# Row maxima moved into the samples' dots, attention weights scaled head by head, and one and a half value blocks moved behind the scores

## What was changed

The query tiles go into the ring ahead of the third value block, and the third and fourth value blocks follow each other, so the value tiles 2 and 3 take the slots of these two blocks, and key tiles 6 and 7 those of the first two query tiles. The value tiles are issued in a new order: tile 2 behind tile 4. TensorE does the first half of the third value block ahead of the query projection and the second half behind the scores. The samples' queries are turned inside a product, behind its third step. VectorE takes the row maxima of heads 0 to 2 inside and right behind the third head's dots. ScalarE takes exponents and weights head by head, and copies the third value block between them. TensorE turns the samples' dots ahead of the second head's values, and ScalarE takes the samples' exponents ahead of the copy of the second head's output.

```diff
--- before.py
+++ after.py
@@ -65,16 +65,16 @@
 EARLY_PAIRS = 4
 
 
-FRONT = [("in", 8), ("k", 4), ("va", 2), ("out", 4), ("vb", 1), ("q", 4), ("vd", 1), ("kc", 8), ("vc", 8), ("o", 4)]
-VALUE_COLS = {"va": 0, "vb": 2, "vd": 3}
-VC_ORDER = [0, 1, 2, 4, 5, 6, 7, 3]
+FRONT = [("in", 8), ("k", 4), ("va", 2), ("out", 4), ("q", 4), ("vb", 2), ("kc", 8), ("vc", 8), ("o", 4)]
+VALUE_COLS = {"va": 0, "vb": 2}
+VC_ORDER = [0, 1, 4, 2, 5, 6, 7, 3]
 START = {}
 _n = HEADROOM
 for _kind, _count in FRONT:
     START[_kind] = _n
     _n += _count
 MOE0 = _n
-KV_ENTRY = [START["k"] + _i for _i in range(4)] + [START["va"], START["va"] + 1, START["vb"], START["vd"]]
+KV_ENTRY = [START["k"] + _i for _i in range(4)] + [START[_k] + _i for _k in ("va", "vb") for _i in range(2)]
 KV_BANK = [6, 7, 6, 7, 6, 5, 6, 7]
 assert MOE0 % RING == 0
 HEAD_SLOTS = W_SLOTS // 2
@@ -633,7 +633,6 @@
                 act.activation(sq[:, k, :], xT[:, k, :], ACT.Square).then_inc(S["x_squared"], 1)
             root(1)
 
-            keep_kv(6, kvtok)
             for o in range(KD):
                 wait_tile(act, "q", "q_done", o)
                 act.activation(qT[:, o, :], ps[o % 4][:, 0:TOK], ACT.Copy, scale=HD ** -0.5).then_inc(S["q_kept"], 1)
@@ -648,19 +647,29 @@
                     act.dma_start(qrow[32 * h:32 * h + 1, :],
                                   qs[0:NB, HD * h:HD * h + HD]).then_inc(S["qrow_loaded"], 16)
 
-            for h in range(H):
+            def exponent(h):
                 act.wait_ge(S["mx_ready"], h + 1)
-                if h == 0:
-                    act.wait_ge(S["dots_done"], 1)
                 for t in range(2):
                     act.activation(pm[:, h, t, :], ps[h][:, NMEM * t:NMEM * t + NMEM], ACT.Exp,
                                    bias=mxn[:, 2 * h + t:2 * h + t + 1],
                                    accum_out=rs[:, 2 * h + t:2 * h + t + 1]).then_inc(S["p_exp"], 1)
-            for h in range(H):
+
+            def weights(h):
                 act.wait_ge(S["rs_ready"], h + 1)
                 for t in range(2):
                     m = act.activation(pm[:, h, t, :], pm[:, h, t, :], ACT.Copy, scale=rs[:, 2 * h + t:2 * h + t + 1])
                 m.then_inc(S["p_scaled"], 1)
+
+            act.wait_ge(S["dots_done"], 1)
+            exponent(0)
+            exponent(1)
+            weights(0)
+            exponent(2)
+            weights(1)
+            keep_kv(6, kvtok)
+            exponent(3)
+            weights(2)
+            weights(3)
             keep_kv(7, kvtok)
             act.wait_ge(S["kv_kept"], 8)
             act.dma_start(outs["mem_v"][0, 0].rearrange("(t p) h d -> p t (h d)", p=P), kvtok).then_inc(S["kv_stored"], 16)
@@ -674,10 +683,9 @@
                                ACT.Copy).then_inc(S["pv_kept"], 1)
 
             keep_head(0)
-            keep_head(1)
-
             act.wait_ge(S["s_chain"], 2)
             act.activation(psS[0:32, :], ps[6][0:32, 0:256], ACT.Exp, bias=smx[0:32, :], accum_out=ssum[0:32, :]).then_inc(S["s_chain"], 1)
+            keep_head(1)
             keep_head(2)
             act.wait_ge(S["s_chain"], 6)
             act.activation(psT, ps[7][:, 0:64].rearrange("p (m c) -> p m c", m=2), ACT.Copy).then_inc(S["s_chain"], 1)
@@ -1017,20 +1025,21 @@
                     elif b == NB - 1:
                         last.then_inc(S["dots_done"], 1)
 
-            for h in range(3):
-                dots(h, range(NB))
+            dots(0, range(NB))
+            dots(1, range(NB))
+            dots(2, range(0, 4))
             largest(0)
+            dots(2, range(4, 8))
             largest(1)
+            largest(2)
             dots(3, range(0, 2))
-            largest(2)
             over_sum(0)
             over_sum(1)
-            dots(3, range(2, 4))
             largest(3)
+            dots(3, range(2, 5))
             over_sum(2)
-            dots(3, range(4, 6))
+            dots(3, range(5, 8))
             over_sum(3)
-            dots(3, range(6, 8))
             dve.wait_ge(S["s_chain"], 1)
             dve.tensor_reduce(smx[0:32, :], ps[6][0:32, 0:256], AX.X, ALU.max, negate=True).then_inc(S["s_chain"], 1)
             dve.wait_ge(S["s_chain"], 3)
@@ -1308,7 +1317,7 @@
                                   start=True, stop=True)
                 m.then_inc(S["freed"], HEADROOM)
 
-            def project(kind, done, src, bank_free, first_wait, skip=0, after=lambda o: None):
+            def project(kind, done, src, bank_free, first_wait, skip=0, between=lambda o: None):
 
                 count = dict(FRONT)[kind]
                 for i in range(count):
@@ -1329,8 +1338,9 @@
                             m = pe.matmul(ps[o % 4][:, 0:TOK], wslot(n)[:, k, half * P:(half + 1) * P],
                                           (xn if o < 4 else sq)[:, k, :] if kind == "in" else src(k),
                                           start=(k == 0), stop=(k == KD - 1))
+                            if k == 2:
+                                between(o)
                         m.then_inc(S["freed" if half else done], 1)
-                        after(o)
 
             def in_free(o):
                 if 4 <= o < 8:
@@ -1420,7 +1430,7 @@
             norm_sum(1)
 
             pe.wait_ge(S["rows_kept"], 1)
-            kv(6)
+            kv(6, (0,))
 
             def q_free(o):
                 if o < 4:
@@ -1446,11 +1456,12 @@
                 m.then_inc(S["score_done"], 1)
 
             project("q", "q_done", lambda k: xn[:, k, :], q_free, lambda k: pe.wait_ge(S["xn_ready"], KD + k + 1),
-                    after=lambda o: turn_query(o // 2 - 1) if o in (2, 4, 6) else None)
+                    between=lambda o: turn_query(o // 2 - 1) if o in (2, 4, 6) else None)
             scores(0)
             turn_query(3)
             for h in range(1, H):
                 scores(h)
+            kv(6, (1,))
             pe.wait_ge(S["qs_kept"], H)
             kv(7)
             for h in range(H):
@@ -1475,12 +1486,12 @@
 
 
             values(0)
-            values(1)
             pe.wait_ge(S["kc_freed"], NB)
             pe.wait_ge(S["pt_kept"], H)
             for t in range(2):
                 m = pe.transpose(ps[6][0:32, P * t:P * t + P], sT[:, t, :], ident[:, :])
             m.then_inc(S["s_chain"], 1)
+            values(1)
             values(2)
             pe.wait_ge(S["s_chain"], 5)
             for t in range(2):
```

## The computation

```python
def cross_attention(xn, k, v, w_q, w_o):
    B, T, _ = xn.shape
    q = (xn @ w_q).reshape(B, T, XA_HEADS, XA_HEAD_DIM)
    s = jnp.einsum('bthd,bmhd->bhtm', q, k.astype(q.dtype)).astype(jnp.float32) * (XA_HEAD_DIM ** -0.5)
    p = jax.nn.softmax(s, axis=-1).astype(v.dtype)
    o = jnp.einsum('bhtm,bmhd->bthd', p, v).reshape(B, T, D_MODEL).astype(xn.dtype)
    return o @ w_o
```

## Where the time went without the edit

| | us |
|---|---|
| median of three runs | 1243.07 (1242.21 to 1243.45) |
| the profiled execution, its time | 1241.76 |
| its span | 1240.2 |
| TensorE busy | 1154.8 (93%) |
| VectorE busy | 336.4 (27%) |
| ScalarE busy | 181.7 (15%) |
| GpSimd busy | 45.3 (4%) |
| DMA, mean | 369 GB/s |

### Profiler output for the unedited kernel

The page is one execution under the profiler, slowest core; times in us unless marked ns, Lnnn a source line. Parts: engine busy times, 40 slices in busy tenths (PEclk is TensorE's granted clock), DMA queues, the critical chain, the costliest instruction groups (busy, mean ns, idle before and its releaser), DMA issues.

```text
span 1240.2 us, 14301 instructions
## 1 busy us (share of the span) xinstructions
PE 1154.8 (93%) x5512; PEld 565.0 (46%) x5512; DVE 336.4 (27%) x814; ACT 181.7 (15%) x355; POOL 45.3 (4%) x87
## 2 busy tenths in 40 slices
PE   8999999898999999999989898989898989999896
PEld 6887888587343343334333342323232323333322
DVE  3795527315212212021212121120202121212113
ACT  3114211403010110111010101101010101010102
POOL 4000003000000000000000000000000000000000
PEclk9999999888899999999999999999999999999999
DMA  9389334993999999999999999999999999999993
GB/s 301 101 271 305 109 133 136 347 426 131 370 430 426 428 426 428 426 429 428 427 429 426 429 427 428 428 427 428 427 428 427 429 426 429 426 429 428 426 429 149
DMA packets 65624, 457.43 MB, mean 369 GB/s; under 512 B 5515, under 2 KB 34435, under 8 KB 40885
## 3 DMA queue, kind: packets, MB, share of 16 engines
q1 hardware_dynamic: 62576, 452.00, 88.7%
q10 hardware_dynamic: 1165, 3.04, 0.6%
q0 software_dynamic: 1856, 2.02, 0.6%
HBM read 453.71 MB, written 3.81 MB: 369 GB/s over the span
## 4 chain that ended last, share of the span: by engine, by line
DMA 49%; PE 44%; DVE 4%; ACT 1%; issue 1%; ACTq 0%; SPq 0%; POOL 0%; DVEq 0%; POOLq 0%
DMA ring<-in_w_e 47%; PE ps L1620 17%; PE ps L1329 10%; PE ps L1639 5%; PE ps L1349 3%; DVE ring L1013 2%; DMA ring<-in_cache_mem_v 1%; PE ps L1596 1%; PE ps L1587 1%; PE ps L1541 1%; PE ps L1276 1%; PE ps L1500 1%; PE ps L1265 1%; PE ps L1532 1%; PE ps L1629 0%
## 5 line engine op out<-in xcount | busy, mean ns | idle before, releaser
L1620 PE MATMUL ps<-ring,mixed 128*64 128x512 f32 x1536 | 346.8, 596 | 39.5 <-DMA ring<-in_w_e 38.4
L1639 PE MATMUL ps<-ring,mixed 128*64 128x512 f32 x1024 | 228.8, 600 | 0.7 <-issue 0.7
L1620 PEld LDWEIGHTS ps<-ring,mixed 128*64 128x64 f32 x1536 | 105.1, 137 | 265.4 <-issue 182.0
L1170 DVE TENSOR_SCALAR mixed<-ps 128x512 f32<-128x512 f32 x32 | 22.1, 691 | 590.7 <-PE ps L1620 590.7
L1639 PEld LDWEIGHTS ps<-ring,mixed 128*64 128x64 f32 x1024 | 71.5, 138 | 156.0 <-issue 143.8
L736 ACT ACTIVATE mixed<-mixed 128x512 f32<-128x512 f32 x32 | 20.2, 630 | 521.6 <-DVE mixed L1170 521.6
L1596 PEld LDWEIGHTS ps<-mixed 128*128 128x128 f32 x512 | 64.2, 200 | 25.8 <-issue 24.3
L1596 PE MATMUL ps<-mixed 128*128 128x128 f32 x512 | 70.1, 292 | 1.3 <-ACT rstd L718 1.3
L746 ACT ACTIVATE mixed<-ps 64x512 f32<-64x512 f32 x64 | 37.8, 591 | 228.4 <-PE ps L1639 228.0
L1620 PE MATMUL ps<-mixed 128*64 128x512 f32 x256 | 58.2, 596 | 9.5 <-DMA mixed<-in_w_e 9.5
L1157 DVE SCALAR_TENSOR_TENSOR mixed<-mixed,gates 128x1024 f32<-128x1024 f32 x15 | 19.3, 1285 | 153.2 <-ACT mixed L746 153.2
(11 more groups left out here) (303 smaller groups left out, 777.1 us busy)
## 6 DMA issues: line engine op xcount, KB each, us to landing
ring<-in_w_e SPq DMA_DIRECT2D x160, 2048.0 KB, 23.4
low<-in_w_e SPq DMA_DIRECT2D x15, 2048.0 KB, 27.7
mixed<-in_w_e SPq DMA_DIRECT2D x15, 2048.0 KB, 32.0
ring<-in_w_in SPq DMA_DIRECT2D x8, 1024.0 KB, 15.6
ring<-in_cache_mem_k SPq DMA_DIRECT2D x8, 1024.0 KB, 4.8
ring<-in_cache_mem_v SPq DMA_DIRECT2D x8, 1024.0 KB, 5.8
ring<-in_w_k SPq DMA_DIRECT2D x4, 1024.0 KB, 8.7
ring<-in_w_v SPq DMA_DIRECT2D x4, 1024.0 KB, 12.6
```

The lines of the kernel that those rows point to most:

```text
L1170: dve.tensor_scalar(g1, ps[0][:, :], LIMIT, None, ALU.min).then_inc(S["g_clamped"], 1)
L1620: m = pe.matmul(ps[gu][CAP * i:CAP * i + CAP, :], xeT[:, k, CAP * e2:CAP * e2 + CAP], w[:, D * gu + 512 * i:D * gu + 512 * i + 512], start ...
L1639: m = pe.matmul(ps[3][CAP * i:CAP * i + CAP, :], hTv[:, k % 4, CAP * (k // 4):CAP * (k // 4) + CAP], ring[:, s, D * (k % 2) + 512 * i:D * ...
```

## Measured

Change in run time: +0.23%.

The changed kernel takes 1244.12 us (median of 17 runs, 1242.35 to 1245.47) where the kernel before, on the same chips, takes 1240.99 (17 runs, 1238.72 to 1243.98). The ratio is 1.0023, 95% interval [1.0015, 1.0032]: slower by 2.9 us, just clear of noise. The profiled execution has a span of 1241.6 us, 1.4 above the one of before.

The account below looks back on a forecast made before the run. The expert weights' stream bounds the kernel, its start set by a chain through the last value tile's transfer. Landing -0.1 and clock +2.3 sum to +2.2 us: 1245.3 us from the median 1243.07, range 1240.6 to 1247.2.

Parts of the forecast that it names:

- The first dot: VectorE's first dot moves from 192.92 to 189.66 us, with the last key tile's landing hidden by 1.3 us.
- The key slots: First key slot release on VectorE at 215.3 us, 2.65 us earlier, with a third maximum of 0.6 us in front.
- the bound of 0.6 us: Most that VectorE's first maximum could save if it ran free beside a GpSimd broadcast; the forecast took nothing saved.
- The landing: Last value tile's transfer: key slots 2.65 us earlier, one more tile queued costs 2.55 us; lands 0.1 us earlier.
- The clock: TensorE's empty wait before the samples' values lowers the granted clock; costs 2.3 us, bounds 0 and 3.4.
- Rival (a): TensorE's clock stays up or recovers before the samples' values: -0.1 us, 1243.0 us; chance 0.21.
- What follows: Last head's values, picking and output projection behind the samples' values: same work, moved as a whole, projection again begun at half speed.
- The sum: Whole kernel: landing -0.1 and clock +2.3 give +2.2 us, 1245.3 us from the median; chance 0.47.
- (c): Values' store is served behind the value tiles, landing 2.65 us earlier: -2.65 us, 1240.4 us; chance 0.09.
- (d): VectorE starts no earlier, as the last key tile or the broadcast comes late: up to +5.4 us, 1248.5; chance 0.05.
- (b): Half-speed stretch of 6.84 us lies fully on the samples' values: +3.75 us, 1246.8 us; chance 0.18.

Follow-up runs that it names:

- e11: Changed kernel with late values' store, tile 2 first, swapped halves of samples' values, first maximum moved into the last head's broadcast; ratio to the kernel before 0.9942.
- e3: Changed kernel with the store of the values issued behind ScalarE's copy of the samples' turned weights; ratio to the kernel before 0.9989.
- e6: Changed kernel with the values' store behind ScalarE's copy of the turned weights and value tile 2 ahead of tile 4; ratio to the kernel before 0.998.
- e5: Changed kernel with 12 idle products in TensorE's wait for the last value tile; ratio to the kernel before 0.9993.
- e8: Changed kernel with the old order of maxima, exponents and weights on VectorE and ScalarE; ratio to the kernel before 1.0002.
- e1: Changed kernel with 27 idle products in TensorE's wait for the last value tile; ratio to the kernel before 1.0033.
- e9: Kernel before with the values' store behind ScalarE's copy of the turned weights and the halves of the samples' values swapped; ratio to the kernel before 1.0004.

## Review

### Why the prediction was right

**The first dot**: 189.66 forecast, 189.67 measured (190.09 less 0.42). The inputs of the projection weren't late and the last key tile was hidden.

**The key slots**: the fourth head's dots forecast at 214.6 (215.3 less the two dots), measured at 214.5. The maximum (208.49 to 209.17) overlapped the broadcast (from 208.96) by 0.2 us and saved nothing, as the next two dots waited out the rest; and the bound of 0.6 us was real: e11 earned it at the key slots, though its time can't show it. There the Trainium skill's rule for tensor reduces (SBUF — State Buffer, Who interferes with whom) holds, 0.68 us in a broadcast against 1.37 us for a dot.

**The landing**: -0.1 us forecast, +0.09 measured. The key slots came free 2.79 us earlier and the last tile landed 0.09 later, so the queue took back 2.88 us, towards the upper end of the 2.5 to 3.0 forecast; in 226 to 228 only 291 GB/s moved. (The lowest row of the kernel before is 350 GB/s, in 228 to 230, not 352; the bound stays 3.0.) That the length of the queue sets the landing is shown from the other side by e3 and e6: less in the queue, earlier landing.

**The clock**: 2.3 us forecast, 9.65 - 7.07 = 2.58 measured, and e5 shows by filling the wait that this is the cause. The size was in part luck: 2.3 was the loss of another burst, and the two bounds allowed 0 to 3.4. Nor is the price always due, as the prediction read the rule: in e8 TensorE waited 3.09 us for the same tile and the values took 7.07 us. The wait was longer than forecast (6.8 us against "3.6 or more"): I moved the softmax chain by its 3.3 us and no more, but it ends 5.8 us earlier, as TensorE's pieces in it, which ran at half clock until 231.7 before, run at full clock now and lie closer. Rival (a) had hoped for the reverse.

**What follows**: here the profile of after was kinder than the forecast, which moved it as a whole. The picking took 3.48 us, not 4.35, and the first residual add came 258.70 - 253.21 = 5.49 us after its projection's start, not 6.10, since the second fall of the clock came only at 253.1. So the first late fill moved by 311.29 - 0.42 - 309.75 = 1.12 us in this pair of executions, while the medians moved by 3.1 and the ratio by 2.9. One pair of profiles doesn't show how the moment of that fall is distributed over executions, and that stays open. The mean granted clock of each execution (1 is 2.4 GHz throughout) goes further. It is 0.984 in the median of the changed kernel's 17 and 0.986 in the 57 executions of the kernel before that stood beside e1 to e8, and 0.988 in e5's 12. A fall of 0.002 over 1240 us is 5 us more at half speed, as the profile has it on the samples' values. Within one kernel the time follows the same figure: of the 20 executions beside e9 to e11, those of the kernel before at 0.983 or 0.984 took 1242.3 to 1243.9 us, those at 0.988 or 0.989 took 1238.5 to 1240.1.

**The sum**: +2.2 us, 0.18%, forecast; 0.23% measured. That they agree this well is partly luck: the one pair of profiles has 1.1 us at the first late fill, since what follows the values was not the same work moved as a whole. The absolute forecast, 1245.3, is 1.2 above the 1244.12 measured, as the three executions it started from had a median of 1243.07, 2.1 above the later 1240.99. Of the rivals, (c) fell with e3 (the store was not behind the tiles, it shared with them), (d) with the first dot, and (b) went too far: of its 6.8 us at half speed the values had 5.2.

### What to carry to other kernels

Where two chains meet in front of one instruction, a change that shortens one is worth nothing until the other is shortened, and the order in which the edits are made decides whether each looks like a gain: the new softmax order lost some 2.6 us while the tile queue ended the wait and won some 3.6 us once it didn't. Count the bytes that are issued behind a release, not only when the release comes. And look at what TensorE does just ahead of a burst on the critical chain: finishing early in front of a wait can cost more than being late.

### What the runs showed of the hardware

Idle products kept the clock up through a wait: with 5.45 us of them in a gap of 7 us the granted clock stayed at 1.0 and the burst behind took 7.07 us instead of 9.65 (e5). And a stretch with little work didn't by itself lower it: in 222 to 224 TensorE worked 0.63 us of 2 in the changed kernel and 0.65 in the kernel before; in 224 to 226 it worked 1.94 us here and the clock stayed at 1.00, while it worked 0.01 us there and the clock fell.
